# The order of the rounded and the low products of the expert rounds, in a two-block transformer kernel

### What does this kernel compute?

```
def swiglu(h, wg, wu, wd):
    return (jax.nn.silu(h @ wg) * (h @ wu)) @ wd
...
logits = h @ router_w + router_b
top_val, top_idx = lax.top_k(logits, 2)
gates = sum(one_hot(top_idx, 8) * softmax(top_val)[..., None])
for e in range(8):
    out = out + gates[..., e:e + 1] * swiglu(h, wg[e], wu[e], wd[e])
```

### What does the change do?

`split_product` is cut in two, `high_product` and `low_product`, and TensorE now runs H(m) ahead of L(m - 1). Step 0 has no low product behind it, and L(41) follows at the end of the round. Which banks, operands and flags belong to a step stands in `columns_of` and `ends_at`, so that both halves can be called apart. `lin_done` is counted up by the low product, as before. No other engine's code is touched: the waits of L2287 and L3295 count the same steps.

```diff
-                def split_product(m, n, banks, acts, k0, k_tiles, start, stop):
-
-                    high, low = (a.rearrange("p (k n) -> p k n", n=n) for a in half_of(m)[1:])
+                def high_product(m, n, banks, acts, k0, k_tiles, start):
+
+                    high = half_of(m)[1].rearrange("p (k n) -> p k n", n=n)
                     pe.wait_ge(sem("high_ready"), i * E_STEPS + (m + 1))
...
+                def low_product(m, n, banks, acts, k0, k_tiles, stop):
+
+                    low = half_of(m)[2].rearrange("p (k n) -> p k n", n=n)
                     pe.wait_ge(sem("low_ready"), i * E_STEPS + (m + 1))
...
-                    return mm
-
+                    mm.then_inc(lin_done, 1)
+
+                def columns_of(m):
+
+                    if m < 4 * GU:
+                        return m, 512, (2 * (m // 2 % 2) + m // 4 % 2,), tokens_hl, 4 * (m % 2), 4
+                    return m, D, (4, 5), hidden_hl, 2 * (m - 4 * GU), 2
+
+                def ends_at(m):
+
+                    return m % 2 == 1 if m < 4 * GU else m == E_STEPS - 1
...
-                            split_product(m, 512, (2 * kind + f % 2,), tokens_hl, 4 * half, 4,
-                                          half == 0, half == 1).then_inc(lin_done, 1)
+                            high_product(*columns_of(m), half == 0)
+                            if m:
+                                low_product(*columns_of(m - 1), ends_at(m - 1))
...
-                        split_product(m, D, (4, 5), hidden_hl, 4 * f + 2 * half, 2,
-                                      f + half == 0, f == GU - 1 and half == 1).then_inc(lin_done, 1)
+                        high_product(*columns_of(m), f + half == 0)
+                        low_product(*columns_of(m - 1), ends_at(m - 1))
...
+                low_product(*columns_of(E_STEPS - 1), True)
```

### Where does the old version spend its time?

How to read it: one execution, slowest core, us unless ns; L and a number is a source line. 1 busy time by engine, 2 the same in 40 slices (tenths; PEclk the granted TensorE clock), 3 DMA queues, 4 the chain that set the end, 5 groups by cost and what they waited for, 6 DMA issues and landing times.

```text
span 2229.3 us, 30640 instructions
## 1 busy us (share of the span) xinstructions
PE 2143.8 (96%) x11803; PEld 1818.6 (82%) x11803; DVE 1730.3 (78%) x1682; ACT 1348.1 (60%) x1450; POOL 108.6 (5%) x139
## 2 busy tenths in 40 slices
PE   6999999999999999999999999999999999999995
PEld 5977897789878695998897788888888888888884
DVE  6566668777764764677779798889889889888996
ACT  4664455555434423443674677777777777777874
POOL 2000000000010010101000000000000000000000
PEclk8999999999999999999999899999999999999998
DMA  8753754457876312777664799999999999999994
GB/s 326 259 204 134 254 188 157 179 195 256 301 245 238 138 66 76 263 257 283 242 226 165 267 380 370 392 365 391 366 389 369 387 378 383 375 380 383 369 387 164
DMA packets 249440, 621.27 MB, mean 279 GB/s; under 512 B 13658, under 2 KB 22213, under 8 KB 249285
## 3 DMA queue, kind: packets, MB, share of 16 engines
q1 hardware_dynamic: 229444, 530.28, 65.0%
q0 software_dynamic: 16864, 81.86, 10.4%
q10 hardware_dynamic: 3042, 7.88, 0.9%
HBM read 611.60 MB, written 12.58 MB: 280 GB/s over the span
## 4 chain that ended last, share of the span: by engine, by line
PE 84%; DVE 9%; ACT 3%; DMA 2%; issue 2%; POOL 0%; ACTq 0%; POOLq 0%; DVEq 0%
PE ps L1564 27%; PE ps L719 15%; PE ps L1569 14%; PE ps L761 9%; PE ps L742 5%; DVE ada L2333 2%; DVE ring_low L2324 2%; PE ps L817 2%; DVE arena L2324 1%; ACT arena L1610 1%; DVE arena L2333 1%; PE ps L1535 1%; PE ps L1353 1%; PE ps L1451 1%; PE ps L1384 1%
## 5 line engine op out<-in xcount | busy, mean ns | idle before, releaser
L3296 DVE TENSOR_TENSOR w_low<-ring,w_high 128x2048 fp32r<-128x2048 f32 x288 | 655.3, 2287 | 87.9 <-PE ps L1569 68.6
L2288 ACT CAST w_high<-ring 128x2048 fp32r<-128x2048 f32 x288 | 549.0, 1910 | 177.5 <-PE ps L1569 161.3
L1613 ACT CAST part_high<-ring 128x1024 fp32r<-128x1024 f32 x287 | 297.4, 1048 | 306.2 <-PE ps L719 130.8
L2324 DVE TENSOR_TENSOR ring_low<-ring,part_high 128x1024 fp32r<-128x1024 f32 x287 | 341.3, 1218 | 152.4 <-ACT part_high L1613 150.7
L1564 PE MATMUL ps<-w_high,tokens_hl 128*128 128x512 f32 x1792 | 449.3, 393 | 0.8 <-ACT w_high L2288 0.8
L1564 PEld LDWEIGHTS ps<-w_high,tokens_hl 128*128 128x128 f32 x1792 | 334.3, 188 | 69.2 <-ACT w_high L2288 0.9
L761 PE MATMUL ps<-part_high,arena_split 128*128 128x512 f32 x752 | 238.4, 398 | 6.1 <-issue 4.2
L1569 PE MATMUL ps<-w_low,tokens_hl 128*128 128x512 f32 x896 | 240.5, 390 | 2.0 <-DVE w_low L3296 2.0
L1564 PE MATMUL ps<-w_high,hidden_hl 128*128 128x512 f32 x896 | 224.1, 392 | 0.0
L1569 PEld LDWEIGHTS ps<-w_low,tokens_hl 128*128 128x128 f32 x896 | 168.4, 188 | 38.2 <-DVE w_low L3296 2.4
L1564 PEld LDWEIGHTS ps<-w_high,hidden_hl 128*128 128x128 f32 x896 | 166.4, 188 | 33.6
(11 more groups left out here) (297 smaller groups left out, 2444.8 us busy)
## 6 DMA issues: line engine op xcount, KB each, us to landing
ring<-in_moe_w_gate SPq DMA_DIRECT2D x96, 1024.0 KB, 7.6
ring<-in_moe_w_up SPq DMA_DIRECT2D x96, 1024.0 KB, 7.8
ring<-in_moe_w_down SPq DMA_DIRECT2D x96, 1024.0 KB, 7.0
slab<-in_ada_w POOLq DMA_DIRECT2D x64, 768.0 KB, 5.4
ring<-in_w_in SPq DMA_DIRECT2D x22, 2048.0 KB, 7.9
ring<-in_w_ff SPq DMA_DIRECT2D x16, 2048.0 KB, 8.8
hT<-in_moe_w_up SPq DMA_DIRECT2D x16, 1024.0 KB, 7.8
hT<-in_moe_w_gate SPq DMA_DIRECT2D x16, 1024.0 KB, 8.3
```

The costliest lines, as they stand in the source:

```text
L1613: L(nc.scalar.copy(o, i), s)
L2288: nc.scalar.copy(high, whole).then_inc(sem("high_ready"), 1)
L2324: L(V.tensor_tensor(o, a, b, op), s)
L3296: V.tensor_tensor(low, whole, high.bitcast(F32), ALU.subtract).then_inc(sem("low_ready"), 1)
```

### How fast was the old version?

| | |
|---|---|
| median of 3 runs | 2229.48 us (2229.1 to 2230.78) |
| the profiled execution, its own time | 2231.1 us |
| its span in the trace | 2229.3 us |
| TensorE busy | 2143.8 us (96%) |
| VectorE busy | 1730.3 us (78%) |
| ScalarE busy | 1348.1 us (60%) |
| HBM read | 611.60 MB |

### Faster or slower?

The kernel now needs 1.1% more time.

| | before | after |
|---|---|---|
| median | 2229.73 us (2229.1 to 2230.78, 4 runs) | 2254.79 us (2253.12 to 2254.95, 4 runs) |
| the profiled execution, its own time | 2231.1 us | 2253.12 us |
| its span | 2229.3 us | 2251.3 us |

The changed kernel is slower by 25.1 us, ratio 1.0112 with a 95% interval of 1.0097 to 1.0127. The forecast was 2253.6 us and 1.1%.

The account below looks back on a forecast made before the run. The rounds were taken as bound by TensorE's matmul rate; 7 x (2.06 + 0.56 + 0.72) + 0.7 = 24.1 us on the median of 2229.48 gave 2253.6 us, slower by 1.1%, range 2245 to 2266.

Parts of the forecast that it names:

- place 1: Steps 4 and 5: casts queued behind the output's store and a table load stall TensorE, 2.06 us per round.
- place 2: Turn of the last hidden block: TensorE arrives before VectorE's product is ready, 0.56 us per round.
- place 3: Step 38: its cast stands behind the rounding of the tokens, so H(38) waits, 0.72 us per round.
- a round in all: Length of one expert round in the changed kernel: 122.4 us instead of 119.0.
- Plain steps free: Ordinary steps: the cast needs 2.15 of 2.50 us, margin 0.35, so they go on at 2.72 us.
- Subtractions, landing places, SyncE: 0: L(m) still follows L(m - 2) by 4.53 us, and fetches have 13.8 us against at most 8.9 to land: 0.
- Matmuls: 0: TensorE's products: as many matmuls of the same shapes, neighbours now alternating between banks, taken as 0.
- The first round, +0.7 us: First expert round: H(1) fills L(0)'s 1.96 us wait, gain 0.6; places 2 and 3 take 1.28; net +0.7.
- The rows behind the gap: Blocks that waited on TensorE: each runs 0.15 us longer, its weight load being bare.
- The clock rival: Place 1's two stalls drop TensorE's clock to half in seven rounds: +12 us, 2265; chance 0.08.
- The rival that the stalls are covered: At step 4, C(4) is not held by the store, so not slower: 2226 us; chance 0.05.
- The drain behind a table load: Before C(5): some 1380 ns more by the skill page, an estimated 10 us over seven rounds; forecast went by the rows.

Follow-up runs that it names:

- the run with all three moves: Changed kernel with the store behind C(4), the last product ahead of S(29) and the token rounding behind C(38): 2229.38 us, ratio 1.0007 to the kernel before.
- the run with seven pieces: Changed kernel with each cast of 2048 columns cut into one of 512 and six of 256: 2306.39 us, ratio 1.0366 to the kernel before.
- the control with seven pieces: Kernel before, in the old order, with each cast cut into one of 512 columns and six of 256: 2255.72 us, ratio 1.0124.

### Why was the prediction right?

| term, per round | forecast | measured | by |
|---|---|---|---|
| place 1, H(4) and H(5) | 2.06 us | 2.05 us | 1.47 gone with the store moved, 0.58 left in the run with all three moves (119.65 - 119.07); straight from the rows, H(3) to H(6) take 1389.35 - 1379.13 = 10.22 us, 2.06 more than three steps of 2.72 |
| place 2, the last turn | 0.56 us | 0.48 us | gone with the product moved |
| place 3, H(38) | 0.72 us | 0.73 us | gone with the token rounding moved, mean of seven rounds (0.79 in the one shown) |
| a round in all | 122.4 us | 122.31 us | H(4) to H(4) |

- *Plain steps free.* Right, and the margin is about as read: with 0.27 us more per cast one further step of a round waits, with 0.56 us about half of all steps do.
- *Subtractions, landing places, SyncE: 0.* Right. VectorE's low parts made TensorE wait once, for 0.4 us, no wait of TensorE in the rounds was for a fetch, and fetches landed in 7.6 us at most in a round (8.9 before).
- *Matmuls: 0.* Right, by the round of 119.08 us with the same order and no idle ahead of a matmul.
- *The first round, +0.7 us.* The wait of L(0) and the low clock went, as forecast, and the casts took it back. From H(0) to H(5) are now 1264.16 - 1248.10 = 16.06 us. Before they were 1267.09 - 1249.38 = 17.71 us, with L(4) too done by then; like for like that is 0.91 less, 16.80. So 0.74 us are won up to H(5), where I had reckoned 0.6. Places 2 and 3 take 0.48 and 0.73 of it back, 1.21, where I had reckoned 1.28: +0.5 us.
- *The rows behind the gap.* I had taken a bare weight load as 0.15 us at each stall. The rows after say the same: H(4) runs for 2.12 us against 1.98.
- *The clock rival.* It fell: with two stalls of 1.18 and 1.10 us a round, seen at the weight loads, the granted clock was 1.00 over all the rounds, and so it was behind the longest stall, 1.61 us ahead of H(4) of the first round (2.03 at the weight load). The rival was a real one all the same: with seven pieces, the clock was at 0.50 behind idles of 1.95 to 2.12 us, as it was behind 1.96 us in the kernel before. The page "TensorE: Matmul & The Clock Gate" of the Trainium skill, section "Why this matters for your kernels", warns of long gaps between bursts of matmuls. For the gaps of the changed kernel the trace agrees; in the run with seven pieces the clock fell behind shorter gaps than the ones the page warns of, and there the measurement decides.
- *The rival that the stalls are covered.* It fell: C(4) waits for the copied output, idle for 2.29 us, and moving the store alone took 1.47 us off a round.
- *The drain behind a table load.* The page "ScalarE: Activation LUTs" of the Trainium skill, "What ACT_TABLE_LOAD costs", adds about 1.38 us to the 1.28 of the load. In the chain above the SiLU starts at 1506.35, 0.01 us behind the end of the load at 1506.34. Here there is no such drain, before or after (before, the SiLU started at 1382.86, the load of 1.28 us at 1381.57).
- *The sum.* 7 x 3.24 = 22.7 us, and 0.5 in the first round, is 23.2 by rounds. The traces say the same: from H(0) of the first round to L(41) of the last are 978.8 us, before 955.5, so 23.3. The spans differ by 22.0, since the first round began 1.28 us earlier in the changed kernel's profile (1248.10 against 1249.38), by something ahead of the rounds that no edit touches. The medians differ by 25.1. The 1.9 us over the 23.2 lie within what single runs of the kernel before differ (2223 to 2232 us beside the experiments). So the mechanism and its terms are right by the rounds, and that the median lies as near as 1.2 us to the forecast is in part luck.

What was off is small: place 2 by 0.08 us, the first round by 0.2, the two other places by 0.01. And the control with seven pieces shows a thing that the prediction did not ask: in the old order the queue of ScalarE was not far from full at the start of a round (steps 0, 4 and 5), though not at places 2 and 3, where nothing waited. What kept whole casts in time there was, by my reading, the window of 5.4 us, and not an empty queue.

### What carries over to other kernels?

When an order is changed on the engine that is always busy, nothing may be there to win, and the question is what its semaphores pace: list for each wait how much work now stands between the count and the need. Then look in the waiting engine's queue for what stands ahead of the paced instruction, a store's issue, a table load, a copy for the next round; the loss is there, and moving that one instruction mends it (three moved lines took 25 us back to under 2). A wider release does not help an instruction that its own queue holds.

### What did the runs show of the hardware that I had not expected?

The share of DMA was 1.02 at 380 GB/s in a round of the kernel before, and is 1.01 at 369 GB/s in a longer round that moves the same bytes (380 x 118.80 and 369 x 122.30 are both 45.1 MB). A share of 1 did not mean that the transfers were the limit: TensorE waited for no fetch in either. The time to landing within a round fell from a median of 7.6 us to 5.8 us, in the answer on the same line of the changed kernel:

```profile
DMA to landing us min/median/max: 4.9/5.8/7.6
```

I have not tried what makes it shorter.
